# Dilated attention beside a weight stream: prompt units of two heads with queries by residue class, sample units by head pair in column strips

## The diff under test

A B prompt unit now holds two heads. Its queries are taken by their residue class modulo 4 (32 of each class), in four strips of 32 output columns. Group 0 is computed as before against all keys; groups 1 and 2 only against the 64 keys of the same class, as blocks of 32 queries by 64 keys. The values of groups 1 and 2 come from a copy ordered by class (vperm), in 8 matmuls of 32 columns. SB units compute scores and values by pair of heads (16 rows), each pair in its own strip of 32 array columns; values have 128 columns instead of 512, and one transpose collects the result. There are 40 units instead of 48, and the values of a unit are issued one unit later, right ahead of the scores of the unit after next. The masks are built by GpSimd and VectorE; new value rows are staged through kst.

```diff
-        UNITS = [("B", 0, 0), ("SB", 0, 0), ("B", 0, 1), ("SA", 0, 0), ("A", 0, 0), ("A", 0, 1),
-                 ("B", 1, 0), ("SB", 1, 0), ("B", 1, 1), ("SA", 1, 0), ("A", 1, 0), ("A", 1, 1)]
+        UNITS = [("A", 0, 0), ("SB", 0, 0), ("B", 0, 0), ("SA", 0, 0), ("B", 0, 1), ("SB", 1, 0),
+                 ("A", 0, 1), ("SA", 1, 0), ("A", 1, 0), ("A", 1, 1)]
+        STEPS = [(1, 2), (2, 3), (4, 3), (3, 3), (3, 4)] + 6 * [(3, 3), (3, 3), (4, 3), (3, 3), (3, 4)] + [
+            (3, 3), (3, 3), (4, 3), (2, 1), (1, 1)]
...
# unit_scores, kind B
-                    for g in range(3):
-                        mm = pe.matmul(psS[:, g, 0:nk], qTb[64 * e:64 * e + 64, 4 * g + j, qs], kTb[64 * e:64 * e + 64, 4 * g + j, 0:nk],
-                                       start=True, stop=True)
+                    for c in range(4):
+                        for h in range(2):
+                            row = slice(64 * h, 64 * h + 64)
+                            q = qTb[row, j, qs].rearrange("p (i c) -> p c i", c=4)[:, c]
+                            mm = pe.matmul(psO[32 * c:32 * c + 32, h, 0:nk], q, kTb[row, j, 0:nk], start=True, stop=True)
+                    for g in range(1, 3):
+                        at = nk + 64 * (g - 1)
+                        for c in range(4):
+                            for h in range(2):
+                                row = slice(64 * h, 64 * h + 64)
+                                q = qTb[row, 4 * g + j, qs].rearrange("p (i c) -> p c i", c=4)[:, c]
+                                k = kTb[row, 4 * g + j, 0:SEQ].rearrange("p (i c) -> p c i", c=4)[:, c]
+                                mm = pe.matmul(psO[32 * c:32 * c + 32, h, at:at + 64], q, k, start=True, stop=True)
...
# unit_scores, kind SB
                     for pr in range(4):
-                        mm = pe.matmul(psS[:, 0, 0:KN], Qb[:, 0, pr], kcache[:, pr, 0], start=pr == 0, stop=pr == 3)
+                        mm = pe.matmul(psS[32 * pr:32 * pr + 16, 0, 0:KN], Qb0[:, pr], kcache[:, pr, 0], start=True, stop=True)
                     for g in range(1, 3):
-                        for pr in range(4):
-                            for c in range(4):
-                                mm = pe.matmul(psS[32 * c:32 * c + 32, g, 0:KN], Qb[:, g, pr, 32 * c:32 * c + 32],
-                                               kcache[:, pr, 4 * g - 3 + c], start=pr == 0, stop=pr == 3)
+                        for c in range(4):
+                            for pr in range(4):
+                                mm = pe.matmul(psS[32 * pr:32 * pr + 16, g, 0:KN], Qbz[:, g - 1, c, pr],
+                                               kcache[:, pr, 4 * g - 3 + c], start=c == 0, stop=c == 3)
...
# turn_probs, kinds A and B
-                    for t in range((3 if kind == "B" else 2) * (qb + 1)):
+                    for t in range(2 * (qb + (2 if kind == "B" else 1))):
...
# unit_values, kind B
-                    for t in range(nb):
-                        g, kb = divmod(t, qb + 1)
-                        col = P + 512 * g + P * j + 64 * e
-                        mm = pe.matmul(psV[64 * e:64 * e + 64, 0:P], vnat[:, kb, col:col + 64], PT[:, t * P:t * P + P],
-                                       start=t == 0, stop=t == nb - 1)
+                    for kb in range(qb + 1):
+                        for h in range(2):
+                            col = P + P * j + 64 * h
+                            pe.matmul(psV[64 * h:64 * h + 64, 0:P], vnat[:, kb, col:col + 64], PT[:, (h * nb + kb) * P:(h * nb + kb + 1) * P],
+                                      start=kb == 0, stop=False, skip_group_check=True)
+                    for c in range(4):
+                        for h in range(2):
+                            at = (h * nb + qb + 1) * P + 32 * c
+                            mm = pe.matmul(psV[64 * h:64 * h + 64, 32 * c:32 * c + 32], vperm[:, c, P * j + 64 * h:P * j + 64 * h + 64],
+                                           PT[:, at:at + 32], start=False, stop=True, skip_group_check=True)
...
# unit_values, kind SB
-                    pe.matmul(psV, PT[:, 0:P], vcache[:, 0], start=True, stop=False, skip_group_check=True)
-                    for g in range(1, 3):
+                    for pr in range(4):
+                        pe.matmul(psV[32 * pr:32 * pr + 16, 0:P], PT[:, 32 * pr:32 * pr + 16], vcache[:, 0, P * pr:P * pr + P],
+                                  start=True, stop=False)
+                    for g in range(2):
                         for c in range(4):
-                            pe.matmul(psV[32 * c:32 * c + 32], PT[:, P * g + 32 * c:P * g + 32 * c + 32], vcache[:, 4 * g - 3 + c],
-                                      start=False, stop=False, skip_group_check=True)
-                    pe.matmul(psV, PT[0:NG * DT, 512:640], vnewb[:], start=False, stop=True,
-                              skip_group_check=True).then_inc(sums, 1)
+                            for pr in range(4):
+                                pe.matmul(psV[32 * pr:32 * pr + 16, 0:P], PTz[:, 256 * g + 64 * c + 16 * pr:256 * g + 64 * c + 16 * pr + 16],
+                                          vcache[:, 4 * g + 1 + c, P * pr:P * pr + P], start=False, stop=False)
+                    for pr in range(4):
+                        mm = pe.matmul(psV[32 * pr:32 * pr + 16, 0:P], PT[0:NG * DT, 512 + 32 * pr:512 + 32 * pr + 16],
+                                       vnewb[:, P * pr:P * pr + P], start=False, stop=True)
+                    mm.then_inc(sums, 1)
...
# turn_sums
-                rows = ident[:, :].rearrange("p (c w) -> p c w", c=4)
-                for pr in range(4):
-                    mm = pe.matmul(psV[:, 16 * pr:16 * pr + 16].rearrange("p (c w) -> p c w", c=4),
-                                   PT[:, P * pr:P * pr + P], rows[:, :, 4 * pr:4 * pr + 4], start=True, stop=True)
+                mm = pe.transpose(psV[:, 0:P], PT[:, 640:768], ident[:])
...
# TensorE's loop over the units
             for U in range(NUNITS):
+                K, (early, late) = step_at(U), STEPS[U]
+                if U > 0:
+                    unit_values(U - 1)
                 if U + 1 < NUNITS:
                     unit_scores(U + 1)
-                before, between, after = steps_of(U)
-                gate_steps(K, before)
+                gate_steps(K, early)
                 if is_sb(U - 1):
                     turn_sums(U - 1)
                 turn_probs(U)
-                gate_steps(K + before, between)
-                unit_values(U)
-                gate_steps(K + before + between, after)
-                K += before + between + after
-            gate_steps(K, 256 - K)
+                gate_steps(K + early, late)
+            unit_values(NUNITS - 1)
+            gate_steps(step_at(NUNITS), 256 - step_at(NUNITS))
```

More of the change, by code:

```diff
@@ L110, in program @@
         ident = sb("ident", [P, P])
-        mask_p = sb("mask_p", [P, 3, 256])
-        mask_c = sb("mask_c", [P, 4, P])
+        mask_a = sb("mask_a", [P, 256])
+        mask_b = [sb("mask_b0", [P, P + 128]), sb("mask_b1", [P, 2 * P + 128])]
+        mask_c = sb("mask_c", [P, 3, P])
+        mask_ca = sb("mask_ca", [P, P])
         sink_p = sb("sink_p", [P, QH_A])
@@ L150, in program @@
         zeroed, staged = sem("zeroed"), sem("staged")
+        mask_set, mask_in, masks_made, vp_in, banks_set = (sem(n) for n in ("mask_set", "mask_in", "masks_made", "vp_in", "banks_set"))
         kc_in, vc_in = sem("kc_in"), sem("vc_in")
@@ L217, in program, with step_at, splits_of @@
         NSINK = 6
-        SINKED = {3: 1, 4: 2, 5: 3, 9: 4, 10: 5, 11: 6}
+        SINKED = {0: 1, 3: 2, 6: 3, 7: 4, 8: 5, 9: 6}
+        STEPS = [(1, 2), (2, 3), (4, 3), (3, 3), (3, 4)] + 6 * [(3, 3), (3, 3), (4, 3), (3, 3), (3, 4)] + [
+            (3, 3), (3, 3), (4, 3), (2, 1), (1, 1)]
+        FIRST_STEPS = 4
+        def step_at(U):
+            return FIRST_STEPS + sum(a + b for a, b in STEPS[:U])
+        def splits_of(U):
+            return range(step_at(U - 1) // 4 + 4 if U else 4, step_at(U) // 4 + 4)
         def unit(U):
@@ L259, in _ @@
                 sp.dma_start(xraw[:, 4 * j:4 * j + 4], xv[:, 4 * j:4 * j + 4]).then_inc(x_in[j], 16)
-            for dst, name in ((rope, "rope"), (ident, "ident"), (mask_p, "mask_p"), (mask_c, "mask_c"),
-                              (mask_n, "mask_n"), (sink_p, "sink_p"), (sink_s, "sink_s"), (vecs, "vecs")):
+            for dst, name in ((rope, "rope"), (ident, "ident"), (sink_p, "sink_p"), (sink_s, "sink_s"), (vecs, "vecs")):
                 sp.dma_start(dst[:], a[name]).then_inc(const_in, 16)
@@ L296, in _ @@
             nc.gpsimd.memset(eps[:], EPS)
+            nc.gpsimd.memset(mask_c[:], NEG)
+            nc.gpsimd.memset(mask_n[:], NEG)
+            nc.gpsimd.memset(mask_b[0][:], NEG).then_inc(mask_set, 1)
+            pool.dma_start(mask_a[:], a["mask_p"][:, 0]).then_inc(mask_in, 16)
+            pool.dma_start(mask_ca[:], a["mask_c"][:, 3]).then_inc(mask_in, 16)
```

(135 more changed lines are left out.)

104 lines of the change are left out of this document (54 added, 50 removed).

## The computation

```python
B_PATTERNS = ((128, 1), (512, 4), (2048, 16))      # window, dilation
# prompt: query t reads keys t - j*dilation, j = 0..127, >= 0
for g, (win, dil) in enumerate(B_PATTERNS):
    o, lse = banded_window_attn(qb[:, :, g, :, None, :], kb[:, :, g], vb[:, :, g], dil)
# sample: the 8 new tokens of a sequence read its cache and themselves
    o, lse = gathered_window_attn(qb[:, :, g, :, None, :], buf, dil)
o_b = combine_dilations(outs, lses)                # softmax over the three log denominators
h = layer_norm(ALPHA * x + mix, ln1_g, ln1_b)      # mix = (ga * br_a + gb * br_b) @ w_out
u = jnp.square(jax.nn.relu(h @ w_ff1 + b_ff1))
y = layer_norm(ALPHA * h + u @ w_ff2 + b_ff2, ln2_g, ln2_b)
```

## Baseline

| what | value |
|---|---|
| profiled execution | 1870.51 us, span 1869.0 us, granted clock 0.994 |
| PE busy | 1828.3 us (98%), 12766 matmul records |
| DVE / ACT / POOL busy | 910.0 (49%) / 763.5 (41%) / 133.4 us (7%) |
| DMA | 369.23 MB, mean 198 GB/s |
| 334 to 715 us, the attention: PE / DVE / ACT busy | 379.69 / 193.32 / 161.52 us of 381, granted clock 1.00, DMA share 0.59 |
| waits of PE there | 1.0 us before an L1161, 0.4 us before an L1181, 0.3 us before an L1210 |
| interval between gate matmuls (L1252 to L1254) | 0.145 us |
| six units (one B at qb 0 to the next) | 481.97 to 529.61 us: 47.6 us |
| L1181, 3 / 6 transposes, to the next instruction | 541.89 to 542.13 / 559.15 to 559.76 us |
| L1204, values of a B unit at qb 0, six records | 544.07 to 544.87 us |
| L1210, values of an A unit at qb 1, eight records | 534.56 to 535.15 us |
| L1232, the sums of an SB unit collected | 558.34 to 559.15 us |

### One profiled run, no edit

One profiled execution on the slowest core, in us unless ns is written; L12 is line 12 of the kernel. 1 busy time (PEld: TensorE's weight loads), 2 busy tenths in 40 slices (PEclk: granted clock), 3 DMA queues, 4 the chain that ended last, 5 costly groups with the idle time before them and its releaser, 6 DMA issues.

```text
span 1869.0 us, 33702 instructions
## 1 busy us (share of the span) xinstructions
PE 1828.3 (98%) x12766; PEld 1767.2 (95%) x12766; DVE 910.0 (49%) x1194; ACT 763.5 (41%) x1100; POOL 133.4 (7%) x239
## 2 busy tenths in 40 slices
PE   7999999999999999999989999999999999999996
PEld 7999999888888889999989999999999999999995
DVE  5545443455555545555664433444344443444455
ACT  5445543344444445433363333343323432343333
POOL 0000000211100110100040000000000000000000
PEclk9999999999999999999989999999999999999998
DMA  8474555575556654655446566665666665666641
GB/s 261 147 263 149 161 168 168 181 289 206 204 207 212 213 174 158 210 182 168 150 159 223 203 215 209 219 216 203 234 214 213 204 223 205 214 221 207 231 152 68
DMA packets 270986, 369.23 MB, mean 198 GB/s; under 512 B 11984, under 2 KB 264592, under 8 KB 267968
## 3 DMA queue, kind: packets, MB, share of 16 engines
q1 hardware_dynamic: 252544, 251.79, 42.7%
q0 software_dynamic: 9088, 106.90, 14.8%
q10 hardware_dynamic: 9280, 9.51, 1.5%
HBM read 356.02 MB, written 70.71 MB: 228 GB/s over the span
## 4 chain that ended last, share of the span: by engine, by line
PE 95%; DVE 2%; ACT 1%; DMA 1%; issue 0%; ACTq 0%; SPq 0%; DVEq 0%
PE psM L1101 25%; PE psM L1103 25%; PE psM L1102 25%; PE psM L1252 4%; PE psM L1254 4%; PE psM L1253 4%; DMA s_raw<-in_w_in_dram 1%; PE psO L1153 1%; PE psM L1204 1%; PE psO L1165 1%; PE psM L1217 1%; PE psT L1181 1%; ACT s_r L696 1%; PE psM L1219 0%; PE psO L1161 0%; PE psO L1157 0%
## 5 line engine op out<-in xcount | busy, mean ns | idle before, releaser
L746 DVE TENSOR_TENSOR s_wlo<-s_raw,s_whi 128x1024 fp32r<-128x1024 f32 x468 | 573.1, 1227 | 680.4 <-ACT s_whi L459 670.6
L459 ACT ACTIVATE s_whi<-s_raw 128x1024 fp32r<-128x1024 f32 x468 | 494.7, 1058 | 793.8 <-PE psM L1103 756.2
L1101 PE MATMUL psM<-s_hhi,s_whi 128*128 128x320 f32 x1024 | 317.4, 310 | 11.0 <-DVE s_hlo L983 11.0
L1102 PE MATMUL psM<-s_hlo,s_whi 128*128 128x320 f32 x1024 | 317.0, 310 | 0.0
L1103 PE MATMUL psM<-s_hhi,s_wlo 128*128 128x320 f32 x1024 | 316.9, 309 | 0.0
L1101 PE MATMUL psM<-s_uhi,s_whi 128*128 128x320 f32 x1016 | 314.2, 309 | 0.0
L1102 PE MATMUL psM<-s_ulo,s_whi 128*128 128x320 f32 x1016 | 313.9, 309 | 0.0
L1103 PE MATMUL psM<-s_uhi,s_wlo 128*128 128x320 f32 x1016 | 313.9, 309 | 0.0
L1101 PE MATMUL psM<-s_xhi,s_whi 128*128 128x320 f32 x736 | 229.4, 312 | 9.4 <-DVE s_xlo L751 9.4
L1103 PE MATMUL psM<-s_xhi,s_wlo 128*128 128x320 f32 x736 | 228.2, 310 | 0.0
L1102 PE MATMUL psM<-s_xlo,s_whi 128*128 128x320 f32 x736 | 228.2, 310 | 0.0
(11 more groups left out here) (201 smaller groups left out, 2212.2 us busy)
## 6 DMA issues: line engine op xcount, KB each, us to landing
s_raw<-in_w_ff_dram SPq DMA_DIRECT2D x256, 512.0 KB, 3.7
s_raw<-in_w_in_dram SPq DMA_DIRECT2D x156, 512.0 KB, 3.8
s_kcache<-in_kT_b_dram POOLq DMA_DIRECT2D x8, 2448.0 KB, 9.9
s_vcache<-in_v_b_dram POOLq DMA_DIRECT2D x8, 2304.0 KB, 8.8
s_raw<-in_w_out_dram SPq DMA_DIRECT2D x32, 512.0 KB, 3.3
out_b_s_dram<-in_cache_b_kv_dram POOLq DMA_DIRECT2D x16, 1008.0 KB, 6.2
s_raw<-in_w_branch_a_dram SPq DMA_DIRECT2D x16, 512.0 KB, 3.7
gates_scratch<-s_gstage ACTq DMA_DIRECT2D x16, 320.0 KB, 3.6
```

The costliest lines, as they stand in the source:

```text
L459: act.activation(whi[:, slot], raw[:, slot], ACT.Copy).then_inc(hi_done, 1)
L746: dve.tensor_tensor(wlo[:, slot], raw[:, slot], whi[:, slot].bitcast(F32), ALU.subtract).then_inc(lo_done, 1)
L1101: pe.matmul(out, wh, hi[:, t0 + k], start=first and k == 0, stop=False)
L1102: pe.matmul(out, wh, lo[:, t0 + k], start=False, stop=False)
```

## Timing with the edit

The edit saved 1.3% of the run time.

The kernel after takes 1847.33 us, the median of four runs (1844.62 to 1849.32), against 1872.00 us before (the median of four): a ratio of 0.9866 with a 95% interval of 0.9849 to 0.9884. That is 24.7 us less, where 45 us were forecast, and 0.3 us above the range given.

A forecast was written before the change was run, and what follows sets the result against it. TensorE's instruction time was taken to bound the stage; 5.2, 4.5 and 1.5 us less per round make 11.2 us, 45 us over four rounds, giving 1827 us, range 1812 to 1847.

The forecast's parts named there:

- TensorE sets the time, and attention takes 159 us of the stage: From 334 to 715 us TensorE is busy 379.69 of 381 us; weight stream needs 222 us, attention the other 159.
- The sample units of mixer B: Mixer B's sample scores, values and sums in narrow strips at 31 ns per record: 2.6 us less per unit, 5.2 per round.
- The prompt units of mixer B: Two units replace mixer B's four prompt units, with 10 instead of 18 transposes: some 4.5 us gained per round.
- Fewer breaks of the gate stream: Values next to scores and two units fewer save some ten breaks of about 0.15 us: 1.5 us per round.
- The sum, 45 us: Sample units, prompt units and fewer breaks together: 11.2 us less per round, 45 us in all.
- the slower side: Softmax chain late at the transposes: 1.5 us wait in each of 40 units, 60 us, 1887 us; unlikely, slower 0.03.
- the distance from scores to transposes remains some 8 us: Reason given for holding a late softmax chain (about 4.5 us with two interposed splits) unlikely.
- DMA share rises to about 0.68: Where the change acts, DMA share goes from 0.60 to about 0.68, while VectorE and ScalarE keep their slack.

## Looking back

### Why the prediction was right in direction and wrong in size

- **The main cause of the measured outcome.** TensorE's work shrank by more than was forecast (14.2 us instead of 11.2 us in each of the four rounds of units that make up the attention), and four new waits with the low clock behind them gave 23.7 us back. In each round TensorE stood still for 2.6 to 7.0 us ahead of the scores of every second sample unit of mixer B, 16.5 us in all, for the new keys in its cache, and ran at a lower clock behind each wait: the scores that followed took 15.6 us in all instead of 8.9 us. With GpSimd loading mixer A's small key cache ahead of the 2.3 MB value cache, and adding the new keys ahead of its wait for mixer A's sample values, the kernel took 1823.67 instead of 1847.33 us. The same edit in the kernel before the change left it at 1871.70 us.
- **"TensorE sets the time, and attention takes 159 us of the stage": right.** The gate matmuls ran from 344.1 to 726.5 us before and from 345.3 to 703.5 us after: 24.2 us of the 24.7 lie there.
- **The sample units of mixer B, forecast 5.2 us less per round: 5.5 us.** Scores fell from 2.93 to 2.22 us, values from 3.76 to 2.42 us, the sums from 0.81 to 0.10 us: 2.76 us less in each of two units. The pace of 31 ns per record, read from the 32-column strips of the kernel before, held for strips of 16 columns (72 records in 2.22 us, 80 in 2.42 us).
- **The prompt units of mixer B, forecast 4.5 us less per round: about 6.0 us.** This term was sized too small, and it was also added up wrong: its own parts (scores 1.5 + 1.9 us, values 1.3 + 1.6 us, eight transposes fewer at some 0.1 us) give 3.6 us against the 9.2 us of the kernel before, so the sum should have been 10.3 us per round and 41 us in all. The scores of a unit took 0.92 and 1.13 us, because the eight blocks of 64 rows and 32 columns lie in different parts of the array and overlap. The paces show it: a record costs 116 ns on the whole array (8 of 136 columns in 0.93 us, in the kernel before), 31 ns in four strips (64 of 136 columns in 2.00 us, there too), and 17 ns in eight blocks (16 of 128 columns in 0.27 us, in the kernel after). The Trainium skill, "TensorE: Matmul & The Clock Gate", Part 3: Packing small matmuls — row/col tiling, says that matmuls placed in different tiles of the array run at the same time, also where both rows and columns are divided. The trace agrees. The values took 0.81 and 1.03 us.
- **Fewer breaks of the gate stream, forecast 1.5 us per round: about 2.7 us, as a remainder.** With the keys' waits removed a round took 81.1 us instead of 95.3; of these 14.2 us less, 5.5 and 6.0 us are the two terms above. What the rest consists of was not measured apart.
- **The sum, 45 us: exceeded, but hidden.** Four rounds at 14.2 us make about 57 us of work removed, an estimate. Without the four waits the kernel gained 47.8 us (1871.45 to 1823.67 us, timed together); some 7 us of waits at the start and a stretch at clock 0.83 still stand in that. The errors of the forecast had opposite signs: about 12 us too little work removed, and about 32 us of waits and low clock not foreseen (57 less the 24.7 us measured). That the measured time came within 20 us of the forecast owes something to luck.
- **The step that failed: the slower side was looked for only in the softmax chain.** That the distance from scores to transposes remains some 8 us was right: a sample unit's scores ended at 446.92 us and its transposes began at 456.67 us, and the chain of mask, maximum, exponential and normalisation made TensorE wait for only 0.3 us at the transposes. Not followed was the other thing that a sample unit needs: its keys. The trace before shows when GpSimd had added them (L335) and when TensorE asked for them (L1161), for the second and the third sequence:

```profile
390.71 0.53 POOL L335 COPY s_kcache<-s_kTb 128x128 f32<-128x128 f32 x2
394.10 1.09 PE L1161 MATMUL psO<-s_kcache,s_QbS 128*128 128x136 f32 x8
429.26 0.53 POOL L335 COPY s_kcache<-s_kTb 128x128 f32<-128x128 f32 x2
441.73 1.09 PE L1161 MATMUL psO<-s_kcache,s_QbS 128*128 128x136 f32 x8
```

The reserve was only 2.9 us for the second sequence, at whose place the 7.0 us wait came, and 12 us for the third, as for all later ones. The change took both ends: the values of mixer A's sample unit, which GpSimd waits for, come one unit later and directly ahead of mixer B's sample scores, and every second such unit stands at the sixth place of ten instead of the eighth of twelve. Which of the two did more was not tried.
- **"DMA share rises to about 0.68": right, but the mean was no argument.** Over the attention it was 0.65 after and 0.68 with the four waits gone. At 360 to 400 us it stood near 1.0, and there transfers set when TensorE goes on: with the new value rows also loaded ahead of the values ordered by class, a wait of 4.5 us gave way to one of 6.5 us in another place, and the kernel took 1826.73 us.

### What to carry to other kernels

When TensorE's work between two steps of another engine shrinks or changes order, read for every operand, caches and their late additions too, when it was ready and when it was asked for, and redo this for the new order; 3 to 12 us of reserve vanished here without a line of the loading code being touched. If a wait shows only "issue", look in the timeline of the engine that signals for the operation that ends where the wait ends. When removing one condition changes nothing, look for a second that is met at the same moment before giving up the theory.

### What the runs showed of the hardware

- Waits of TensorE of 2.6 to 7.0 us in an otherwise full stream each cost a further 1.1 to 2.0 us at a lower clock. Around the shortest, of 2.6 us, the granted clock fell to 0.86 and 0.71 in the two stretches of 4 us from 478 us, and the 72 records of the scores behind it took 3.8 us instead of 2.2; behind the other three they took 3.4 to 4.2 us. The Trainium skill, "TensorE: Matmul & The Clock Gate", HAM oscillation — how this bites in real kernels, describes that a wait for data lets the clock fall and the next block starts slow; the trace agrees.
- The narrow blocks did not lower the clock: with the four waits gone, every window of 20 us from 380 to 700 us stood at clock 1.00, sample units in strips of 16 columns included.
- A transfer of 68 KB took 10.2 us to land when issued behind one of 2.3 MB, and 18.5 us in a stretch with a DMA share near 1.0. While the copies to the outputs and the caches of the next sequence were under way on GpSimd's queue, the chain stayed 20.45 us on a weight load of the other queue, where the median is about 4 us. The Trainium skill, "DMA: Bandwidth & Descriptors", Issuing engines are not separate DMA queues, states that transfers of all engines run on the same 16 DMA engines and interleave; the last figure is in line with it.
